# Trailing-window sums of the pooling branch: made by GpSimd from x in SBUF, in place of a product with a pooling matrix on PE

**Trace summary.** The page is one execution under the profiler, slowest core; times in us unless marked ns, Lnnn a source line. Parts: engine busy times, 40 slices in busy tenths (PEclk is TensorE's granted clock), DMA queues, the critical chain, the costliest instruction groups (busy, mean ns, idle before and its releaser), DMA issues.

```text
span 357.5 us, 3943 instructions; the slowest of 8 cores (352.6 to 357.5 us)
## 1 busy us (share of the span) xinstructions
PE 309.3 (87%) x1321; PEld 152.8 (43%) x1321; DVE 134.1 (38%) x220; ACT 127.3 (36%) x174; POOL 4.0 (1%) x9
## 2 busy tenths in 40 slices
PE   0644989889999999997999599969997999999990
PEld 0323646354556563533333224747632333344330
DVE  0610578778687764865620302211003000000003
ACT  2401438696969837457601302131004020000001
POOL 1100000000000000000000000000000000000000
PEclk9985699999999999999888678877886788888896
DMA  6519999999959999999999999999799899999801
GB/s 140 207 36 249 326 321 358 334 346 344 336 215 301 347 326 306 323 342 339 341 340 342 347 344 340 331 302 358 223 308 337 260 299 335 352 341 340 276 3 30
DMA packets 16404, 104.07 MB, mean 291 GB/s; under 512 B 1876, under 2 KB 2339, under 8 KB 5632
## 3 DMA queue, kind: packets, MB, share of 16 engines
q1 hardware_dynamic: 15584, 101.73, 85.6%
q0 software_dynamic: 352, 1.62, 1.6%
q10 hardware_dynamic: 448, 0.47, 0.7%
HBM read 103.55 MB, written 0.26 MB: 290 GB/s over the span
## 4 chain that ended last, share of the span: by engine, by line
PE 67%; DVE 8%; ACT 7%; SPq 7%; issue 6%; DMA 4%; DVEq 1%; ACTq 0%
PE ps L401 35%; PE ps L504 8%; PE ps L432 5%; PE ps L415 4%; DMA ring<-weights 4%; SPq L360 3%; PE ps L677 3%; PE ps L648 2%; PE ps L663 2%; SPq L369 2%; PE ps L519 2%; PE ps L455 2%; PE ps L442 1%; ACT L872 1%; SPq L367 1%
## 5 line engine op out<-in xcount | busy, mean ns | idle before, releaser
L401 PE MATMUL ps<-ring,x_t 128*64 128x512 f32 (+1 forms) x152 | 42.0, 721 | 0.6 <-DVE x_t L1159 0.6
L401 PE MATMUL ps<-ring,xo 128*64 128x512 f32 x120 | 28.6, 602 | 0.0
L401 PEld LDWEIGHTS ps<-ring,x_t 128*64 128x64 f32 x152 | 14.0, 168 | 26.5 <-issue 26.5
L1203 DVE TENSOR_TENSOR hid<-ps,silu 128x512 f32<-128x512 f32 (+1 forms) x3 | 1.9, 647 | 47.7 <-PE ps L401 47.7
L1012 DVE SCALAR_TENSOR_TENSOR v<-zl,par,v 128x512 f32<-128x512 f32 x24 | 18.0, 750 | 4.2 <-ACT v L780 2.6
L401 PE MATMUL ps<-ring,hid_t 128*64 128x512 f32 x72 | 18.2, 664 | 0.0
L504 PE MATMUL ps<-x_h,w_h 128*128 128x512 f32 x64 | 17.8, 413 | 0.2 <-DVE x_l L956 0.2
L1133 DVE BATCH_NORM_STATS2 stats<-ps 128x6 f32<-128x512 f32 x3 | 2.1, 699 | 41.9 <-PE ps L725 23.5
L504 PE MATMUL ps<-x_l,w_h 128*128 128x512 f32 x64 | 17.1, 403 | 0.0
L504 PE MATMUL ps<-x_h,w_l 128*128 128x512 f32 x64 | 17.1, 403 | 0.0
L519 PE MATMUL ps<-v,rate 128*128 128x512 f32 x32 | 15.7, 614 | 0.6 <-DVE v L1016 0.6
(11 more groups left out here) (196 smaller groups left out, 457.8 us busy)
## 6 DMA issues: line engine op xcount, KB each, us to landing
ring<-weights SPq DMA_DIRECT2D x70, 1024.0 KB, 14.0
late_ring<-weights SPq DMA_DIRECT2D x9, 1024.0 KB, 19.0
ring<-weights SPq DMA_DIRECT2D x10, 512.0 KB, 16.9
mid_ring<-weights SPq DMA_DIRECT2D x4, 1024.0 KB, 16.6
ring<-weights SPq DMA_DIRECT2D x4, 768.0 KB, 7.7
late_ring<-weights SPq DMA_DIRECT2D x3, 768.0 KB, 8.9
x_raw<-x_window SPq DMA_DIRECT2D x4, 512.0 KB, 11.4
mem<-mem_rows POOLq DMA_DIRECT2D x1, 1024.0 KB, 11.7
```

The costliest lines, as they stand in the source:

```text
L401: ins = nc.tensor.matmul(ps[half * T:(half + 1) * T, bank, 0:w], stationary(2 * u + k2), src[:, at:at + w], start=start and k2 == 0, stop= ...
```

**Timings so far.**

| what | value |
|---|---|
| time, median of 3 runs | 347.55 us (346.72 to 358.96) |
| the profiled execution: its span, core 7, the slowest | 357.5 us |
| spans of the 8 cores in it | 352.6 to 357.5 us |
| PE, DVE, ACT, POOL busy | 309.3, 134.1, 127.3, 4.0 us |
| HBM read | 103.55 MB, 290 GB/s over the span |
| idle of PE before L532, put down to pool_m | 10.1 us |
| the DMA issue of L369 in the chain that ended last | 2% of the span |

**Computes.**

```python
def multiscale_pool(u, pool_w, pool_scale):
    cs = jnp.cumsum(uf, axis=1)
    count = jnp.arange(1, s + 1, dtype=jnp.float32)[None, :, None]
    for g, win in enumerate(POOL_WINDOWS):
        sl = slice(g * POOL_GROUP_DIM, (g + 1) * POOL_GROUP_DIM)
        c = cs[..., sl]
        lag = jnp.pad(c, ((0, 0), (win, 0), (0, 0)))[:, :s]
        outs.append((c - lag) / jnp.minimum(count, float(win)) - uf[..., sl])
    p = jnp.stack(outs, axis=2).astype(u.dtype)
    y = jnp.einsum("bsgc,gcd->bsgd", p, pool_w).reshape(bsz, s, POOL_WIDTH)
    return y * pool_scale

def hybrid_mixer(x, ...):
    z = x @ w_in + b_in
    z_pool, z_lru, z_b, z_c, z_h, z_gate = jnp.split(z, SPLIT_POINTS, axis=-1)
    y_pool = multiscale_pool(z_pool, pool_w, pool_scale)
    ...
```

**Change tried.** The two inputs `x_rows` and `pool_mat` and the product `pooled_x` with its four ACT copies are gone. GpSimd copies 80 tokens of x (64 own and 16 before) from `x_raw` to `x_near`, and makes the sums of each window by adding the sums of half that window to themselves shifted; it multiplies by 1/count, from a table `counts` of 128 x 256 loaded after the second weight unit, and subtracts x. `xp_t` is written by GpSimd. The first rate product, b and gate0 wait for less, pool waits for `pooled_done`, and so does ACT ahead of its copies to `c_tok`. The sums lie for the time in the SBUF of `gate`. The input x comes as four blocks, each contiguous in HBM.

```diff
-PH = max(WINDOWS) - 1
+PH = max(WINDOWS)
...
-    x_window = dram("x_window", [P, KT, SEQ])
-    x_rows = dram("x_rows", [PH + T, D])
-    pool_mat = dram("pool_mat", [PH + T, GROUPS * T])
+    x_window = dram("x_window", [KT // 2, P, 2, SEQ])
+    counts = dram("counts", [P, GROUPS * T])
...
-        xo = sb("xo", [P, KT, T])
+        x_near = sb("x_near", [P, KT, PH + T])
+        xo = x_near[:, :, PH:]
...
-                        sp.dma_start(x_raw[:, tiles_in, :], x_window[:, tiles_in, :]).then_inc(x_in[part], 16)
-                    sp.dma_start(xr[:], x_rows).then_inc(xr_in, 16)
-                    sp.dma_start(pool_m[:], pool_mat).then_inc(xr_in, 16)
+                        sp.dma_start(x_raw[:, tiles_in, :], x_window[part]).then_inc(x_in[part], 16)
                 if n == 1:
+                    sp.dma_start(inv_count[:].rearrange("p g t -> p (g t)"), counts).then_inc(counts_in, 16)
                     sp.dma_start(rate[:].rearrange("p m g n -> p (m g n)"), rate_w[:, 0, :]).then_inc(rate_in[0], 16)
...
-            nc.gpsimd.tensor_copy(xo[:], x_raw[:, :, SEQ - T:SEQ]).then_inc(own_copied, 1)
+            nc.gpsimd.tensor_copy(x_near[:], x_raw[:, :, SEQ - T - PH:SEQ]).then_inc(own_copied, 1)
+
+            def window_sums():
+                pool.wait_ge(x_lo, KT // 2)
+                pool.wait_ge(own_copied, 1)
+                spare = gate[:].rearrange("p j n -> p (j n)")
+                wide_sum = PH + T
+                sums = [spare[:, n * KT * wide_sum:(n + 1) * KT * wide_sum].rearrange("p (k t) -> p k t", k=KT)
+                        for n in range(2)]
+                src, steps = x_near, 0
+                for g, window in enumerate(WINDOWS):
+                    length, shift, dst = PH + T - window, window // 2, sums[g % 2]
+                    nc.gpsimd.tensor_tensor(dst[:, :, 0:length], src[:, :, 1 - (g > 0):1 - (g > 0) + length],
+                                            src[:, :, 1 - (g > 0) + shift:1 - (g > 0) + shift + length],
+                                            ALU.add).then_inc(window_step, 1)
+                    steps += 1
+                    pool.wait_ge(window_step, steps)
+                    if g == 0:
+                        pool.wait_ge(counts_in, 16)
+                    at = PH - window
+                    part = xp_t[:, :, g * T:(g + 1) * T]
+                    nc.gpsimd.tensor_tensor(part, dst[:, :, at:at + T],
+                                            inv_count[:, g, :].unsqueeze(1).broadcast_to([P, KT, T]),
+                                            ALU.mult).then_inc(window_step, 1)
+                    steps += 1
+                    pool.wait_ge(window_step, steps)
+                    nc.gpsimd.tensor_tensor(part, part, xo, ALU.subtract).then_inc(pooled_done, 1)
+                    src = dst
+
+            window_sums()
...
                     if first:
                         pe.wait_ge(own_copied, 1)
-                        pe.wait_ge(xp_copied, 3)
                     product("b", u, B_BANK, own, start=first, stop=last)
                 elif name == "pool":
                     if first:
                         pe.wait_ge(b_copied, 1)
                         pe.wait_ge(gate_done, 1)
+                        pe.wait_ge(pooled_done, GROUPS)
...
-                        pe.wait_ge(*((xp_copied, 4), (sc_step, 2), (sc_step, 2))[j])
+                        pe.wait_ge(*((mask_copied, 1), (sc_step, 2), (sc_step, 2))[j])
...
-                if m == 0:
-                    pe.wait_ge(xp_copied, 2)
-                else:
+                if m:
                     pe.wait_ge(i_done, m)
...
-                if m == 0:
-                    pooled_x()
...
-            for n in range(KT // 2):
-                act.wait_ge(xp_full, n + 1)
-                copy(xp_t[:, 2 * n:2 * n + 2, :], tiles(XP_BANKS[n], 2)).then_inc(xp_copied, 1)
             act.wait_ge(par_in, 16)
...
                 if m == 3:
+                    act.wait_ge(pooled_done, GROUPS)
                     leave(KT, c_tok, C_BANKS, c_copied)
```

More of the change, by code:

```diff
@@ L200, in build_program @@
             mask = sb("mask", [P, SEQ], scope)
-            with ExitStack() as first:
-                xr = sb("xr", [PH + T, D], first)
-                pool_m = sb("pool_m", [PH + T, GROUPS * T], first)
             b_tok = sb("b_tok", [P, HALF], scope)
@@ L214, in build_program @@
             w_l = sb("w_l", [P, KT, P], scope, F32R)
+            with ExitStack() as first:
+                inv_count = sb("inv_count", [P, GROUPS, T], first)
             c_tok = sb("c_tok", [TH, D], scope)
@@ L252, in build_program @@
         rate_in = [sem(f"rate_in{n}") for n in range(2)]
-        xr_in, par_in, rows_ok, mats_ok, mem_in, stored = (
-            sem(n) for n in ("xr_in", "par_in", "rows_ok", "mats_ok", "mem_in",
+        counts_in, par_in, rows_ok, mats_ok, mem_in, stored = (
+            sem(n) for n in ("counts_in", "par_in", "rows_ok", "mats_ok", "mem_in",
                              "stored"))
@@ L258, in build_program @@
         wide_full = sem("wide_full")
-        xp_full, mask_full, z_full, ri_full, ct_full, ht_full, bt_full, pt_full, scale_full, mt_full = (
-            sem(n) for n in ("xp_full", "mask_full", "z_full", "ri_full", "ct_full", "ht_full", "bt_full", "pt_full",
+        mask_full, z_full, ri_full, ct_full, ht_full, bt_full, pt_full, scale_full, mt_full = (
+            sem(n) for n in ("mask_full", "z_full", "ri_full", "ct_full", "ht_full", "bt_full", "pt_full",
                              "scale_full", "mt_full"))
@@ L266, in build_program @@
         x_hi, wide_hi, w_hi = (sem(n) for n in ("x_hi", "wide_hi", "w_hi"))
-        xt_act, xp_copied, tap0_done, r_done, i_done, a_done, tanh_done, root_done, own_done, soft_exp = (
-            sem(n) for n in ("xt_act", "xp_copied", "tap0_done", "r_done", "i_done", "a_done", "tanh_done", "root_done",
+        xt_act, tap0_done, r_done, i_done, a_done, tanh_done, root_done, own_done, soft_exp = (
+            sem(n) for n in ("xt_act", "tap0_done", "r_done", "i_done", "a_done", "tanh_done", "root_done",
                              "own_done", "soft_exp"))
@@ L276, in build_program @@
         silu_done, hidt_copied, gb_copied = (sem(n) for n in ("silu_done", "hidt_copied", "gb_copied"))
-        own_copied = sem("own_copied")
+        own_copied, window_step, pooled_done = (sem(n) for n in ("own_copied", "window_step", "pooled_done"))
         x_lo, wide_lo, w_lo = (sem(n) for n in ("x_lo", "wide_lo", "w_lo"))
@@ L339, in build_program @@
         R_BANK, I_BANK = 2, 3
-        XP_BANKS, MASK_BANK = (2, 3, 7, 4), 4
+        MASK_BANK = 4
         C_BANKS, H_BANKS, B_BANK, POOL_BANKS, GATE_BANK = (5, 6), (5, 6), 7, (7, 4), (4, 5, 6)
@@ L1256, in _constants @@
 def _constants():
-    pool, mask = [], []
+    counts, mask = [], []
     for core in range(CORES):
-        m = np.zeros((PH + T, GROUPS, T), np.float32)
+        m = np.zeros((GROUPS, T), np.float32)
         for g, window in enumerate(WINDOWS):
             for t in range(T):
[L1263 to L1266, removed]
+                m[g, t] = np.float32(1.0) / np.float32(min(core * T + t + 1, window))
+        counts.append(np.repeat(m.reshape(1, GROUPS * T), P, axis=0))
         row = np.zeros(D, np.float32)
@@ L1273, in _constants @@
     mats = np.concatenate([eye, eye * np.float32(ALPHA), same * np.float32(0.5), same * sign], axis=1)
-    return pool, mask, picks, mats
+    return counts, mask, picks, mats
 def kernel(**inputs):
@@ L1283 @@
     x, mem = w["x"][0], w["mem"][0]
-    pool, mask, picks, mats = _constants()
+    counts, mask, picks, mats = _constants()
     ln_g, ln_b, b_in = w["ln_g"][0], w["ln_b"][0], w["b_in"][0]
@@ L1303 @@
         maps.append(shared | {
-            "x_window": turned(end - SEQ),
-            "x_rows": np.ascontiguousarray(padded[end - T - PH:end]), "pool_mat": pool[core],
+            "x_window": np.ascontiguousarray(turned(end - SEQ).reshape(P, KT // 2, 2, SEQ).transpose(1, 0, 2, 3)),
+            "counts": counts[core],
             "rows": np.stack([*(b_in[n * D:(n + 1) * D] for n in (5, 6, 7)), w["pool_scale"][0], ln_g[2], ln_b[2],
```

**After the run.** Run time went down by 2.9%.

The changed kernel takes 337.4 us (337.05 and 337.74 us in two executions). Against the kernel before on the same chip the ratio is 0.9714, with a 95% interval of 0.965 to 0.9778: 2.9% faster, some 10 us of 347.5 us.

A forecast was written before the change was run, and what follows sets the result against it. DMA was taken as busy nearly throughout from 40 us, PE close behind, so the early start counts. From 347.5 us, 12 (DMA) to 15 us (PE) come off, GpSimd's work hidden: about 334 us, range 329 to 341.

The forecast's parts named there:

- the sum: Whole kernel: 347.5 us less 12 to 15 us gained at the start, about 334 us.
- DMA loses 11.5 us at 27 GB/s: Start of the weight stream: 11.5 us at 27 instead of about 340 GB/s are 10.6 us.
- 12 us come back: DMA at the start: 10.6 us from the slow stretch and 1.2 us from 0.4 MB less, about 12 us.
- the first wide weight unit lands near 19 us: Start of the weight stream: the first weight unit lands near 19 us instead of about 34.
- PE starts its product at 23 to 25 us: First wide product, after a split of some 3 us on ACT and DVE: PE is 13 to 15 us earlier.
- shift nearly alike: DMA about 12 us and PE 13 to 15 us earlier from the start, so little should be caught later.
- GpSimd's twelve operations take 37 us and stay hidden: Pooling sums from 17 to 54 us, some 37 us; first taker ACT, before copying c_tok near 66 us.
- The doubling for two operands: GpSimd's pooling operations: each takes twice the 1.54 us of its copy of 512 elements, having two operands.
- that very row: Profile row of GpSimd's copy of 512 elements per partition, 1.54 us, taken as base for its twelve operations.
- The way to the other side: GpSimd three times slower, slowing DVE; ACT waits until some 125 us; 13 us lost, 350 us or more; slower 0.02.
- the 7.17 us of pooling product on PE: Start of PE: the pooling product from 31.58 us takes 7.17 us before the first wide product, and is removed.

**Why the prediction came out, and where it missed.**

The forecast was 334 us (329 to 341), faster; the kernel takes 337.4 us, 2.9% less than before. The main cause of the gain is the one that the forecast named first: the two operands of the pooling product had 79 rows each, and their transfers held the weight stream at 27 GB/s for some 11 us at the very start (15.2 to 26.4 us). With nothing changed but 80 rows in place of 79, the kernel before took 335.45 us (ratio 0.9624); with the two 79-row loads put back into the changed kernel, and nobody using their data, it took 352.17 us (ratio 1.0111). So the change of engine gained nothing, and the time is inside the range only because the range was wide: nothing in the sum stood for the 4 to 5 us that GpSimd's work took back. Read as a table:

| ratio to the kernel before | pooled by PE | pooled by GpSimd |
|---|---|---|
| with the 79-row loads | 1 | 1.0111 |
| without them | 0.9624 (80 rows) | 0.9714 |

Down each column the loads are worth 3.8 to 4.0%, 13 to 14 us. Across each row GpSimd in place of PE costs 0.9 to 1.1%, 3 to 4 us. The lower row's two intervals (0.9582 to 0.9667, and 0.965 to 0.9778) just overlap, and its two runs were made in different sets.

Point by point:

- That DMA loses 11.5 us at 27 GB/s, and that 12 us come back: right in mechanism. The stretch at 27 GB/s lasted 11.3 us. Of the 12 us, 1.2 us were for 0.4 MB less to read; the new table of counts adds 0.13 MB, so it is 0.28 MB less (103.55 and 103.27 MB), by an estimate at 340 GB/s 0.8 us. In the stretch the busy share of the 16 DMA engines together was 0.06, one sixteenth, as if one of them did all the work. The Trainium skill, page "DMA: Bandwidth & Descriptors", section "Why a DMA increments its semaphore by 16 and not by 1", says that a copy runs on the largest number of engines, up to 16, that divides the slowest dimension of both its sides. 79 is prime, which leaves one engine by that rule, and 80 gives 16; the share of 0.06 with 79 rows, and 0.99 from 10 to 20 us with 80, agree.
- That the first wide weight unit lands near 19 us, and PE starts its product at 23 to 25 us: right. ACT split the unit at 19.31 us, after a wait for DVE; without the sums ACT waited for the unit itself until 19.02 us. PE started at 22.94 us, 15.2 us earlier than before.
- That the chain of DMA and that of PE "shift nearly alike, so little of it should be caught later", which gave 12 to 15 us: this is the step that failed. PE was 15.2 us ahead at the first wide product and 8.4 us ahead at the first gate unit. The missing 7 us were lost between 27 and 44 us, where DVE was held up by GpSimd: three steps of a convolution took it 5.05 us in place of 2.47 us. PE waited 7.48 us for the low part of the next wide weight unit and then ran at half clock for some 5 us. The slots of the weight ring came free later for it, the stream dipped to 231 and 198 GB/s (346 and 288 GB/s in the same stretches without the sums), and the last weights, which the end waits for, were there at 322.70 us and not at 319.04 us. With the sums left out and the pooled x filled with zeros the kernel took 333.31 us, which is within what the sum of 12 to 15 us allows. The measured gain is some 10 us; the term that was left at zero is GpSimd's effect on DVE, worth 4 to 5 us.
- That GpSimd's twelve operations take 37 us and stay hidden: half right. They took 19.7 us (19.37 to 39.02 us), 1.2 to 1.3 us each where undisturbed and up to 2.1 us beside DVE, and nobody waited for their result. The doubling for two operands was right, and its base was not: the copy of 1.54 us ran beside DVE, and in the kernel before with 80 rows, where DVE was free for nearly all of it, the same copy took 0.61 us; twice that is 1.2 us. So that very row already held a delay by DVE. The operations weren't free all the same, and the forecast looked at the wrong thing: when their result was ready, and not what they did to DVE meanwhile.
- The way to the other side, in which GpSimd is three times slower, "slows DVE beside it", ACT waits for it, and the kernel takes 350 us or more: GpSimd was twice as fast as assumed, and ACT never waited for it, but the slowing of DVE, named there and given no price of its own, is what took the 4 to 5 us.
- That the 7.17 us of pooling product on PE were worth saving: hardly. The wait for the 79-row loads had made them out of 3.62 us, by the half clock behind it. The kernel before with 80 rows, product and copies in it, against the changed kernel with no pooling at all is 335.45 - 333.31, about 2 us.

**What to carry to other kernels.**

Look at the number of rows of every load before moving work between engines: two loads of 79 rows cost 13 us at the head of a weight stream that sets the end, and one row of padding removed them. When a large change gains, run the smallest part of it alone: here one changed line, 80 rows in place of 79, gave more than the whole change. Work for GpSimd isn't free because nobody waits for it; ask what DVE does in the same time, and whether something waits for DVE. And look what ran beside an operation before taking its time as a base.

**What the runs showed of the hardware.**

A small DVE operation can wait for the end of a GpSimd operation many times its length. `soft` on 8 elements per partition takes 0.17 us alone. Beside the sums, it started at 33.76 us and ended at 34.99 us, 0.03 us after the GpSimd operation of 33.43 + 1.53 us; the next ended at 36.22 us, 0.03 us after that of 34.92 + 1.27 us. It goes the other way as well: beside DVE's split of a weight unit, which kept its 1.23 us, a GpSimd operation took 2.09 us in place of 1.27 us. The two engines seem to take turns by whole operations. The Trainium skill, page "SBUF — State Buffer", section "Who interferes with whom", calls it an exclusive lock on a shared pair of ports, which takes in DVE operations with two SBUF inputs and some with one in a two-port mode. The trace agrees: the operation `zl`, with one of its two tensors in PSUM, took 0.75 us beside the sums as it does without them, while `v` with two SBUF inputs went from 0.82 to 1.68 us each.

An issue on a DMA queue can hold what stands behind it: while the 79-row loads were moving, the issue of the next weight unit took 11.12 us, where at the same place it takes 0.64 to 0.76 us in the runs without them, and DMA as a whole moved 27 GB/s at a busy share of 0.06. Which limit of the queue stops it no row here shows.

PE's granted clock fell to half while it stood idle. Behind 10.06 us of idle time in the kernel before, its products ran at 0.50 from 31.58 to some 41 us; behind 7.48 us in the changed kernel they did so from 44.40 to some 50 us. Two wide products took 1.06 us there and 0.62 us at 1.00. Shorter idle time did it in one case and not in another: 2.47 us were followed by 1.01 to 1.05 us for two products in the kernel without the sums, and by 0.65 us in the kernel before with 80 rows. And the first products of an execution took 1.05 us for two, as at half speed, though the granted clock reads 1.00 there.
